# Ten raw weight slots with three buffer pairs, against eight slots with four, in a gated state-space decoder layer

## What was changed

The ring has ten raw slots, there are three pairs of `wh` and `wl`, and a split is made two halves ahead. A slot and a pair's tile are 4 KB in each partition, so the SBUF used stays the same. The auxiliary loads and stores that are placed by RING move two places on in the stream.

```diff
-RING = 8
-NBUF = 4
-AHEAD = 3
+RING = 10
+NBUF = 3
+AHEAD = 2
```

## The computation

```python
def hybrid_layer(x, h0_re, h0_im, conv_buf, w_in, ...):
    proj = jnp.einsum('bld,dn->bln', x, w_in)           # 2048 -> 10240
    u_a, z_a, b_c, c_c, h_c, z_c, g_a, g_c = jnp.split(proj, SPLIT_POINTS, axis=-1)
    y_a, hr, hi = ssm_branch(u_a, h0_re, h0_im, ...)    # diagonal complex scan, GELU, GLU (1024 x 1024)
    y_a = (y_a * jax.nn.silu(z_a)) @ w_out_a            # 1024 -> 2048
    y_c, new_buf = conv_branch(b_c, c_c, h_c, conv_buf, conv_w)
    y_c = (y_c * jax.nn.silu(z_c)) @ w_out_c            # 1024 -> 2048
    merged = jax.nn.sigmoid(g_a) * y_a + jax.nn.sigmoid(g_c) * y_c
    out = merged @ w_o                                  # 2048 -> 2048
    r = (DN_ALPHA * x + out).astype(jnp.float32)
    ...                                                 # LayerNorm of r
```

## The kernel as it stood

| | before |
|---|---|
| time, median of 3 runs | 482.61 us (481.36 to 498.15) |
| time of the profiled execution | 488.26 us |
| its span on the slowest core (core 3) | 486.5 us |
| spans of the cores in it | 476.4 to 486.5 us |
| TensorE matmuls busy | 393.0 us (81%) |
| VectorE busy | 228.8 us (47%) |
| ScalarE busy | 116.6 us (24%) |
| bytes moved by the core's transfers | 137.81 MB, mean 283 GB/s |
| weight queue, share of 16 DMA engines | 85.9% |

### One profiled run, no edit

The page is one execution under the profiler, slowest core; times in us unless marked ns, Lnnn a source line. Parts: engine busy times, 40 slices in busy tenths (PEclk is TensorE's granted clock), DMA queues, the critical chain, the costliest instruction groups (busy, mean ns, idle before and its releaser), DMA issues.

```text
span 486.5 us, 15195 instructions; the slowest of 8 cores (476.4 to 486.5 us)
## 1 busy us (share of the span) xinstructions
PE 393.0 (81%) x6986; PEld 344.6 (71%) x6986; DVE 228.8 (47%) x435; ACT 116.6 (24%) x146; POOL 51.1 (10%) x110
## 2 busy tenths in 40 slices
PE   2969999699999966777878888687876777889990
PEld 1848888588888766777868777687876777846550
DVE  2571025944211022448936655768620001388886
ACT  3554067522711200000000000100010000266661
POOL 4860770003000000000000000000000000000002
PEclk9979999899999997999889998799898888999996
DMA  7998748959999999999999999789999999999941
GB/s 212 309 310 276 220 178 316 286 154 284 298 270 297 279 257 296 333 300 293 268 351 314 308 319 299 279 269 328 293 316 323 326 289 311 317 341 336 344 177 54
DMA packets 40560, 137.81 MB, mean 283 GB/s; under 512 B 5472, under 2 KB 8032, under 8 KB 39744
## 3 DMA queue, kind: packets, MB, share of 16 engines
q1 hardware_dynamic: 40144, 132.57, 85.9%
q0 software_dynamic: 352, 4.26, 2.7%
HBM read 135.97 MB, written 0.84 MB: 281 GB/s over the span
## 4 chain that ended last, share of the span: by engine, by line
PE 59%; DVE 12%; issue 11%; DMA 10%; POOL 5%; ACT 1%; DVEq 0%; SPq 0%; POOLq 0%
PE ps L675 38%; DMA raw<-in_w 9%; PE ps L540 6%; PE ps L541 6%; PE ps L542 6%; DVE wl L868 2%; POOL s_t L1241 1%; PE ps L634 1%; PE ps L616 1%; DMA par<-in_par 1%; DVE s_sc L1020 1%; DVE v L1008 1%; ACT wh L728 1%; PE ps L644 1%; DVE cv_tmp L1052 1%
## 5 line engine op out<-in xcount | busy, mean ns | idle before, releaser
L675 PE MATMUL ps<-xo,raw 128*64 128x80 f32 (+1 forms) x4608 | 181.6, 240 | 30.6 <-issue 25.7
L675 PEld LDWEIGHTS ps<-xo,raw 128*64 128x64 f32 x4608 | 174.3, 142 | 37.9 <-issue 32.0
L868 DVE TENSOR_TENSOR wl<-raw,wh 128x1024 fp32r<-128x1024 f32 x48 | 58.5, 1239 | 75.6 <-ACT wh L728 75.0
L728 ACT ACTIVATE wh<-raw 128x1024 fp32r<-128x1024 f32 x48 | 50.5, 1059 | 54.2 <-DMA raw<-in_w 46.0
L1348 POOL TENSOR_TENSOR r_all<-r_all,ln_b 80x512 f32<-80x512 f32 x2 | 3.4, 1742 | 362.4 <-ACT r_all L856 362.4
L540 PE MATMUL ps<-wh,xh 128*128 128x512 f32 x90 | 37.9, 421 | 4.0 <-DVE wl L868 4.0
L541 PE MATMUL ps<-wl,xh 128*128 128x512 f32 x90 | 36.8, 409 | 0.0
L542 PE MATMUL ps<-wh,xl 128*128 128x512 f32 x90 | 36.7, 408 | 0.0
L944 DVE TENSOR_TENSOR wp<-ps,b_sm 128x256 f32<-128x256 f32 x24 | 9.4, 418 | 46.0 <-PE ps L616 46.0
L675 PE MATMUL ps<-yc,raw 128*64 128x80 f32 x512 | 22.0, 253 | 9.7 <-issue 9.7
L540 PE MATMUL ps<-wh,mh 128*80 128x512 f32 x64 | 25.6, 400 | 4.3 <-DVE wl L868 4.3
(11 more groups left out here) (196 smaller groups left out, 435.1 us busy)
## 6 DMA issues: line engine op xcount, KB each, us to landing
raw<-in_w SPq DMA_DIRECT2D x232, 512.0 KB, 7.7
pw<-pk_dram POOLq DMA_DIRECT2D x2, 2048.0 KB, 15.9
raw<-in_xp SPq DMA_DIRECT2D x8, 384.0 KB, 9.8
xo<-in_xo SPq DMA_DIRECT2D x4, 260.0 KB, 8.7
bz<-in_bz SPq DMA_DIRECT2D x1, 1024.0 KB, 9.4
cz<-in_cz SPq DMA_DIRECT2D x1, 1024.0 KB, 11.3
qrow<-pk_dram SPq DMA_DIRECT2D x8, 128.0 KB, 10.1
ln_g<-in_ln SPq DMA_DIRECT2D x1, 640.0 KB, 10.6
```

Source lines behind the costliest of these rows:

```text
L675: ins = pe.matmul(out[at:at + WIDE, :], raw[:, slot, kk * P + at:kk * P + at + WIDE], src[:, first + kk, own], start=first + kk == 0, stop ...
L728: act.activation(high, words, ACT.Copy).then_inc(hi_ready, 1)
L868: tt(low, words, high.bitcast(F32), ALU.subtract).then_inc(lo_ready, 1)
```

## Expected

TensorE was taken to set the pace up to about 160 us, then the stream of weights nearly everywhere. Slots at -6.2 us and stalls at +5.1 us summed to -1.1 us, giving 481.5 us, range 476 to 487.

## Timing with the edit

The edit cost 1.8% of the run time.

| | before | after |
|---|---|---|
| time, median | 483.6 us (481.36 to 498.15, 4 runs) | 492.92 us (489.36 to 493.41, 4 runs) |
| ratio to before, 95% interval | | 1.0178 [1.0126, 1.023] |
| span of the slowest core in the profile | 486.5 us (core 3) | 490.8 us (core 2) |
| time of the profiled execution | 488.26 us | 492.58 us |

The ratios here compare undisturbed runs alone, while a median is of all runs, so the two need not agree. The profiled execution of before was itself 4.7 us above its median, so the two profiles show less of the difference than the times do; what follows therefore leans on stretches inside the traces and on the ratios.

What follows compares the result with a forecast made beforehand.

Steps and rivals of the forecast that it cites:

- the stall at half 15: Split of half 15, behind ScalarE's first sines, ends about 77.9 us; TensorE begins at 75.75 us: a stall of 2.1 us.
- two slots: Two more ring slots let the weight stream run 3.1 us further ahead where TensorE is waited for; -6.2 us in all.
- The first half of it: Slots' gain where the bound passes from TensorE to the weight stream near 160 us: up to 3.1 us.
- the second: Slots' gain after the scans, where 5.2 us of transfer time are idle: up to 3.1 us more.
- Halves 29 and 57: Their splits now follow ScalarE's gate of a job that ends just before: estimated stalls of 2 and 1 us.
- Three pairs suffice: Output projection at the end: three halves take 3.8 us, 1.26 us each, under the stream's 1.53 us.
- the sum: Whole kernel: -6.2 us from the slots and +5.1 us from the stalls make -1.1 us, no measurable change.
- The strongest way to be slower: Stream already late enough that slots bring nothing; stalls, with a slow clock in the last halves, stay: 488 us.

## Looking back

### Why the prediction was wrong

The prediction was 481.5 us, in a range of 476 to 487, with no measurable change; the kernel went from 483.6 to 492.92 us, a ratio of 1.0178 [1.0126, 1.023]. That is inside the 2% to which the prediction gave most of its chances, but the loss is clear of the noise and the time lies above the range.

**The main cause.** With splits made two halves ahead, ScalarE comes to the split of half 15 only after its first sines of the powers. It starts after 1.28 us of table load and three steps of about 1 us, and the time from the exponential ahead of it to VectorE's part of the split grows from 4.7 to 9.1 us on all eight cores. After the change TensorE reaches half 15 before its `wl` on all of them, and its mean wait grows from 2.52 to 5.79 us. At the end of the last u half (the first quarter of the stream, up to half 57) the eight cores are 7.2 us later on mean, 169.1 us against 161.8. Of that 3.3 us are this longer wait, 0.8 us the half itself, which ran slower, 1.4 us waits ahead of halves 29 and 57, and 1.8 us a later arrival of TensorE at half 15, whose reason wasn't isolated. With this one split moved one half later in the kernel before, and nothing else changed, the ratio was 1.0182 [1.0137, 1.0228]; with this one split moved back in the changed kernel it fell to 1.0099 [1.0054, 1.0144]: by itself it is worth 0.8% in the one kernel and 1.8% in the other. With the eight slots and four pairs kept and only the splits made two halves ahead it was 1.0165 [1.0059, 1.0271].

**The step that failed first: the stall at half 15, sized at 2.1 us.** The prediction let the split of half 15 end at 77.9 us, behind the first sines, with TensorE there at 75.75 us. Place and mechanism were right. The end was about right: it was 76.75 + 1.23 = 77.98 us on core 2, and 75.3 to 78.8 us on the eight cores. The other side of the difference was wrong. TensorE's arrival at 75.75 us was read from core 3, the slowest core of the profile, which was the only one of eight that did not already wait there before. The others arrived between 68.1 and 69.9 us. A core that waits already has no slack to take up any of the delay. The delay was 4.4 us, not 2.1, and placing the split late cost 1.8% by itself. How 4.4 us at one place become 8.9 us of time in that run isn't settled. On the mean of the eight cores it was 6.6 us (481.2 to 487.7), so a part of the 8.9 is that of the slowest core alone. Another part is seen: a core that had waited long ran the half at a lower granted clock. On core 1 the half, from its first matmul to the first after it, took 82.69 - 75.39 = 7.30 us at a granted clock of 0.70 (its first 5.7 us) after a wait of 7.63 us, against 76.29 - 70.51 = 5.78 us at 1.00 after 0.35 us before. Over the eight cores the half grew by 0.8 us, from 7.12 to 7.92. The rest stays open.

**The step that failed second: two slots, sized at -6.2 us.** The first half of it was there and was given back; the second was not seen. From ScalarE's first copy of the second side of u out of the accumulators (L766 to L769) to VectorE's third fold of the scan's weights (L944) takes 26.5 to 27.4 us (medians of eight cores) in the four kernels of this study with eight slots, and 22.3 to 23.7 us in the four with ten: about 3.7 us, close to the 3.1 forecast. In the time, ten slots with three pairs and the old split distance gave 1.0047 [1.0001, 1.0093], and eight slots with the same pairs and distance 1.0028 [0.9986, 1.0071]: no gain. From the third fold to ScalarE's seventh gate (L820) the ten-slot kernels take 36.7 to 38.7 us, against 34.5 to 36.2, which gives back nearly 2 us. Moving the copy of the parameter rows 5 us earlier in a ten-slot kernel left it at 1.0046 [1.0014, 1.0077]. So beside three pairs the slots bring nothing that lasts. One limit is seen: in the trace with ten slots, three pairs and the old split distance the output projection takes 12.1 to 12.3 us for a job of eight halves on every core (the last one aside), which is the pace of three pairs, so weights that come sooner don't shorten it there. Ten slots with four pairs were not run, and where the rest of the 3.7 us goes was not isolated.

**Halves 29 and 57, estimated at 2 and 1 us.** The mechanism was right: their splits came behind ScalarE's gate of a job that had just ended. The waits were 0.53 and 0.89 us on every core.

**Three pairs suffice.** That held: with three pairs alone the ratio was 1.0028. But the reason given, 1.26 us for a half against the stream's 1.53, was too low on two counts. TensorE's own matmuls take 1.39 us for a half, and once in a job VectorE's addition and statistics let TensorE stand for about 1 us. So in the changed kernel a job of eight halves takes 12.16 us, 1.52 us for a half, and no transfer is in the chain there. That three pairs kept up with the stream's 1.53 us was by a margin of 0.01 us, which is luck; where the stream doesn't hold a job back, four pairs take 11.3 us for it.

**A cost that was not in the sum.** With half 15 put back, the splits two ahead still took 35.6 us between the first and the last addition of the output projection, against 34.2 us with all splits three ahead: 1.4 us, all of it in the last job (11.3 us against 9.9). The kernel before, bound by its stream there, took 35.1 us.

**The strongest way to be slower** was stated as slots that bring nothing and stalls that stay, with a slow clock in the last halves, at 488 us. It is the nearest to what came: the slots' gain didn't last, and one stall was larger. The slow clock was no part of it: from 430 to 470 us the granted clock was 1.00 on the slowest core of either profile.

### What to carry to other kernels

The distance at which an engine prepares data ahead is also a position in its program: one step less can put a short job behind a long one in the same queue, and the price is the work that it now stands behind. For each instruction that moves, compare the new time of its result with the time at which its reader arrives on every core, not on the slowest alone, as a reader that already waits has no slack for the delay. More slots bring nothing where the ring is already full and its reader stands, as here at half 15, and a gain in the stream ends where another loop, here that of three buffer pairs, has the same pace.

### What the runs showed that was not expected

Ten slots were as full as eight. On core 1 of the changed kernel, while TensorE worked on half 15 after its wait and then took up the straight halves, the transfers came to a stop (stretch, length, busy us by engine, granted clock, DMA share, GB/s):

```profile
75.30:81.00 5.70, 5.61 (x18) 4.50 (x19) 3.28 (x5) 3.04 (x3) 0.63 (x1) 0.70 0.32 98
81.00:84.00 3.00, 3.00 (x46) 2.41 (x45) 0.00 (x0) 0.00 (x0) 0.00 (x0) 1.00 0.00 0
```

The stretch of half 15 on the same core of the kernel before:

```profile
70.50:76.20 5.70, 5.69 (x24) 4.44 (x24) 5.06 (x6) 5.63 (x6) 0.00 (x0) 1.00 0.98 303
```

Of TensorE's two levels, 1.2 and 2.4 GHz, the second window lies wholly at the higher, the first partly at the lower; ahead of it TensorE had stood for 7.63 us, before only for 0.35. The transfers of the kernel before ran on at 303 GB/s, those of the changed kernel fell to 98 and then to 0. It isn't a matter of ten slots alone: on core 0 of the kernel before, where TensorE had stood for 3.82 us, they moved 303 GB/s for 5.7 us from the start of the half and then 5 GB/s for 2.4 us. In the first window of the changed kernel they moved 98 x 5.7 = 559 KB, about one half of 512 KB (half 15's own slot, freed by its split); the other nine slots held halves that TensorE had not come to. That reading is from the order of the slots; it fits SyncE's waits in that stretch (60 to 90 us), 7.4 us for the `wl` of a split and 30.6 us for TensorE, and was not tested by itself.

The load of the powers, 4 MB through GpSimd's queue among the weights, gained little from an earlier start: issued 5 us earlier in the kernel with ten slots and three pairs, it let the exponential begin only 1.1 us earlier (medians of eight cores, one trace of each kernel, on two chips).
